# Modulation by quarters of the channels at first, the x norm summed in four token groups, two modulation chunks in the second norm's pause, and twelve raw weight slots late in a hybrid attention / pooling / convolution layer

## The chip, the cores and the metric

The kernel runs on all 8 cores of one Trainium2 chip. No core talks to another: each computes its own slice of the tokens and reads all the weights. The metric is the device time of the slowest core, in microseconds. A core has five engines that run side by side: TensorE (PE, matrix products into PSUM), VectorE (DVE), ScalarE (ACT), GpSimd (POOL) and SyncE (SP), which here issues nearly all DMAs. Line numbers (L389) are those of the kernel before.

## The reference

One layer (D = 1024) over 1024 latent tokens with condition `c` and 256 context tokens with `c_ctx`:

```
m = silu(cond) @ w_mod + b_mod                       # 6 x 1024 per condition
shift1, scale1, gate1, shift2, scale2, gate2 = split(m, 6)
h = rmsnorm(x, norm1_g) * (1 + scale1) + shift1
q, k, v, p_in, c_in, g_in = split(h @ w_in)
y_a = attention(q, k, v) @ w_oa      # latent: 8 x 16 neighbourhood + 256 cached context keys
y_b = pool_mixer(p_in) @ w_ob        # centred means of 2, 4, 8, 16 tokens
y_c = conv_mixer(c_in) @ w_oc        # depthwise, width 31, layer norm
gates = sigmoid(g_in + b_gate)
x = x + gate1 * ((gates[0]*y_a + gates[1]*y_b + gates[2]*y_c) @ w_out)
h2 = rmsnorm(x, norm2_g) * (1 + scale2) + shift2
a, b = split(h2 @ w_gu, 2);  x = x + gate2 * ((silu(a) * b) @ w_down)
y = rmsnorm(x, final_g)
```

Outputs are y for both groups and the new context keys and values. All is float32.

## The kernel before

**Tokens.** A core owns 128 latent tokens (two grid rows) and 32 context tokens, NO = 160 in all. Keys and values are needed for a window of nine rows (576 latent tokens) and all 256 context tokens: T = 832 tokens, channels on the 128 partitions, in eight tiles `k` of 128 channels.

**Precision.** A product at float32 accuracy is made of parts that TensorE takes fast: a weight tile W is split into `hi` (a rounded copy, made by ACT in `upper`, L756) and `lo` = W - hi (made by DVE in `lower`, L1010), the activations likewise (`x_upper`, `x_lower`), and hi*hi + hi*lo + lo*hi is summed in PSUM. Some weights, those of the modulation and of the branches (`mod`, `mix`), are used unsplit, as plain float32.

**Weights.** They are laid out on the host as one stream of 172 *units* of 512 KB (128 x 1024), in the order UNITS. `load(u)` puts unit u into raw slot `u % 6`, once unit u - 6 has been split or used (L333). The split parts go round a ring of four. So SP can be at most six units ahead. SP issues in program order: a DMA that must wait holds back those behind it.

**Modulation.** The 6144 columns of `w_mod` come in 12 chunks of 512 columns (four tiles `m` of 128 channels), four units each. `mod_unit` (L407) multiplies with silu(c), which fills only 2 of 32 columns of the stationary operand, so four channel tiles are placed in the four column groups of the array; ACT copies the result out of PSUM (`copy_mod`, L772), TensorE transposes it (`mod_turn`, L415, four 128 x 128 transposes), DVE adds the four groups and the bias (`mod_sum`, L1021, L1025). The order of the chunks is scale1 first half, shift1 first half, scale1 second half, shift1 second half, then the rest. Eleven chunks are made before the attention; the last, the second half of gate2, has one unit ahead of the output projection and three in the pause of the second norm.

**Opening.** x arrives in four DMAs of two channel tiles. ACT squares all eight tiles (L766), DVE adds them in pairs (L1247), TensorE sums over channels with a matrix of ones (`sum_squares`, L424), ACT takes the root (L894), DVE the reciprocal `rstd`, 128 x 832, in two halves (L1250). DVE then scales four channel tiles (`x_scaled`, L1043), which needs chunk 0, and splits them (`x_lower`, L1037) after ACT (`x_upper`, L778), which needs chunk 1. The first three of eight key / value projections run together (`kv_together`, L438): for each channel tile k = 0 to 3 one step of each of the three, so that TensorE has work while chunks 2 and 3, which the other four channel tiles need, are still on their way. Then follow, for n = 0 to 7, the rest of projection n (four steps for n < 3, eight later), one modulation chunk, and for the values a transposition (`v_turn`, L484).

**Middle.** q, pooling and convolution inputs, then 24 gate projections in ten steps `s`, with the attention heads woven in: scores of head s (L530), maximum (DVE), exponential (ACT), transposition of the probabilities, values. The context tokens' softmax is normalised by DVE (`ctx_normalise`, L1125) and transposed by TensorE (`ctx_turn`, L557) in step 1. The convolution's 31 taps run on POOL and DVE.

**End.** Eight `mix` units (L617), eight `out` units (L389 and L390; per unit DVE adds the residual, L1065 and L1225, ACT squares it, L876, and TensorE sums it, `sum_own`, L633), the second norm (L880, L1234, L982, L1348), 44 `up` units, 22 `down` units, the final norm. In the out loop ACT splits the unit three ahead in the ring before it squares the residual: at m = 5 that is the first `up` unit, and DVE splits it before it makes residual 5.

Each engine's instructions are written out in a fixed order; waits are on semaphores only. The code of the functions that the change touches:

## Time and profile before

| | |
|---|---|
| time, median of 3 runs | 445.33 us (445.11 to 446.03) |
| the profiled execution | 448.8 us, span 447.0 us (core 3; the cores' spans go from 436.8 to 447.0) |
| busy on core 3 | PE 90%, PEld (TensorE's weight loads) 82%, DVE 68%, ACT 49%, POOL 29% |
| chain that ended last | PE 65%, DVE 16%, DMA 9%, ACT 5%, issue 4% |
| DMA | 99.44 MB, mean 222 GB/s |

A matmul of float32 data is recorded as two instructions. The granted clock is given as a share of TensorE's full clock: 1.00 is 2.4 GHz, 0.50 is 1.2 GHz. The page cuts the span into 40 slices; these show that TensorE is below 9 tenths in the first four slices (to 45 us), in slice 17 and in slices 25 to 27, and that the DMAs move little in slice 23:

```profile
PE   0576999999999999699899998879999999999993
PEclk9998999999999999699999999989999999999998
DMA  7989878975975869645445179647887777869601
GB/s 191 326 251 337 279 243 257 319 245 196 282 258 182 242 187 292 190 123 182 154 141 189 60 236 288 218 142 258 268 278 269 268 249 259 250 213 287 230 0 59
```

### The profile page before, as it was taken

To read this page: it belongs to the slowest core of one execution; us is meant where nothing else is said; L and a number is where in the kernel's file an instruction comes from. 1 tells how busy PE (TensorE), PEld (TensorE's weight loads), DVE (VectorE), ACT (ScalarE), POOL (GpSimd) and SP (SyncE) were. 2 spreads that over 40 slices of the span, in tenths; PEclk is the share of its full clock that TensorE was granted. 3 is DMA by queue.
4 is the path that set the end of the run, shared out by engine and by line. 5 is a ranking of instruction groups with operands and counts; after the bars stand their busy time and mean duration, and the time that the engine had idled before them with its cause. 6 is when DMAs were issued, how large, how long until landed. Compare 5 with 4: busy or idle time off the path is not lost.

```text
span 447.0 us, 7412 instructions; the slowest of 8 cores (436.8 to 447.0 us)
## 1 busy us (share of the span) xinstructions
PE 403.5 (90%) x2832; PEld 367.0 (82%) x2832; DVE 302.7 (68%) x555; ACT 220.9 (49%) x387; POOL 128.0 (29%) x164
## 2 busy tenths in 40 slices
PE   0576999999999999699899998879999999999993
PEld 0215667788899999699799997749999999999992
DVE  0488442421236999799888589687998888878763
ACT  4416152222235673654665637447657566665530
POOL 0000040000002039999700002443364444522210
PEclk9998999999999999699999999989999999999998
DMA  7989878975975869645445179647887777869601
GB/s 191 326 251 337 279 243 257 319 245 196 282 258 182 242 187 292 190 123 182 154 141 189 60 236 288 218 142 258 268 278 269 268 249 259 250 213 287 230 0 59
DMA packets 32130, 99.44 MB, mean 222 GB/s; under 512 B 4576, under 2 KB 7776, under 8 KB 32096
## 3 DMA queue, kind: packets, MB, share of 16 engines
q1 hardware_dynamic: 30944, 96.62, 67.2%
q10 hardware_dynamic: 1152, 2.36, 1.8%
q8 instruction: 22, 0.36, 0.3%
q14 instruction: 12, 0.10, 0.1%
HBM read 98.18 MB, written 0.79 MB: 221 GB/s over the span
## 4 chain that ended last, share of the span: by engine, by line
PE 65%; DVE 16%; DMA 9%; ACT 5%; issue 4%; SPq 0%; DVEq 0%; ACTq 0%
PE ps L389 22%; PE ps L438 16%; PE ps L390 9%; DMA w_raw<-weights_dram 7%; DVE w_lo L1010 6%; PE ps L407 4%; PE ps L501 4%; DMA x<-xT_dram 2%; ACT w_hi L756 2%; PE ps L617 2%; PE ps L502 1%; PE ps L424 1%; PE ps L415 1%; DVE conv_tap L1162 1%; PE ps L633 1%
## 5 line engine op out<-in xcount | busy, mean ns | idle before, releaser
L1010 DVE TENSOR_TENSOR w_lo<-w_raw,w_hi 128x1024 fp32r<-128x1024 f32 x116 | 144.8, 1252 | 37.3 <-ACT w_hi L756 36.7
L756 ACT ACTIVATE w_hi<-w_raw 128x1024 fp32r<-128x1024 f32 x116 | 120.7, 1055 | 54.8 <-PE ps L390 33.1
L389 PE MATMUL ps<-h_hi_lo,w_hi 128*128 128x320 f32 x352 | 92.5, 350 | 2.8 <-DVE h_hi_lo L1348 2.7
L390 PE MATMUL ps<-h_hi_lo,w_lo 128*128 128x160 f32 x352 | 83.7, 238 | 0.0
L389 PEld LDWEIGHTS ps<-h_hi_lo,w_hi 128*128 128x128 f32 x352 | 67.0, 190 | 4.1 <-issue 3.5
L390 PEld LDWEIGHTS ps<-h_hi_lo,w_lo 128*128 128x128 f32 x352 | 68.2, 194 | 0.0
L438 PE MATMUL ps<-x_hi_lo,w_hi 128*128 128x416 f32 x256 | 61.0, 360 | 3.2 <-DVE x_hi_lo L1037 3.2
L501 PE MATMUL ps<-x_mixers_hi_lo,w_hi 128*128 128x320 f32 x224 | 61.5, 357 | 0.0
L438 PEld LDWEIGHTS ps<-x_hi_lo,w_hi 128*128 128x128 f32 x256 | 47.9, 192 | 8.0 <-issue 6.0
L502 PE MATMUL ps<-x_mixers_hi_lo,w_lo 128*128 128x160 f32 x224 | 53.5, 239 | 0.0
L389 PE MATMUL ps<-hidden_hi_lo,w_hi 128*128 128x320 f32 x176 | 46.2, 348 | 0.0
L502 PEld LDWEIGHTS ps<-x_mixers_hi_lo,w_lo 128*128 128x128 f32 x224 | 44.1, 197 | 0.0
L501 PEld LDWEIGHTS ps<-x_mixers_hi_lo,w_hi 128*128 128x128 f32 x224 | 43.6, 194 | 0.6
L390 PE MATMUL ps<-hidden_hi_lo,w_lo 128*128 128x160 f32 x176 | 41.5, 236 | 0.0
L438 PE MATMUL ps<-x_hi_lo,w_lo 128*128 128x416 f32 x128 | 34.8, 353 | 0.0
L390 PEld LDWEIGHTS ps<-hidden_hi_lo,w_lo 128*128 128x128 f32 x176 | 33.6, 191 | 0.0
L389 PEld LDWEIGHTS ps<-hidden_hi_lo,w_hi 128*128 128x128 f32 x176 | 33.0, 187 | 0.0
L407 PE MATMUL ps<-w_raw,silu_c_stack 128*32 128x512 f32 x192 | 29.9, 604 | 3.1 <-DMA w_raw<-weights_dram 3.1
L1467 POOL TENSOR_TENSOR up_rows<-up_rows 128x160 f32<-128x160 f32 x22 | 16.8, 765 | 50.3 <-DVE up_rows L1065 50.2
L1457 POOL TENSOR_SCALAR x_normed<-x_own,gain 128x128 f32<-128x128 f32 (+1 forms) x16 | 10.6, 671 | 63.9 <-DVE x_own L1225 63.9
L1469 POOL TENSOR_TENSOR up_rows<-up_rows 128x160 f32<-128x160 f32 x22 | 26.7, 1215 | 1.7
L1021 DVE TENSOR_REDUCE mod<-ps 128x8 f32<-128x32 f32 x12 | 2.3, 190 | 35.5 <-PE ps L415 35.5
(182 smaller groups left out, 655.5 us busy)
## 6 DMA issues: line engine op xcount, KB each, us to landing
w_raw<-weights_dram SPq DMA_DIRECT2D x172, 512.0 KB, 5.3
x<-xT_dram SPq DMA_DIRECT2D x4, 832.0 KB, 12.0
bias<-rpb_dram ACTq DMA_DIRECT2D x8, 288.0 KB, 4.4
x_own<-xT_dram SPq DMA_DIRECT2D x1, 640.0 KB, 6.8
yT_dram<-x_normed SPq DMA_DIRECT2D x4, 160.0 KB, 2.1
past_k<-past_kT_dram SPq DMA_DIRECT2D x1, 512.0 KB, 11.0
...
```

Source lines behind the costliest of these rows:

```text
L389: mm(out[:, 0:2 * NO], wh, rows[:, 0:2 * NO], start=first, stop=False)
L390: return mm(out[:, 0:NO], wl, rows[:, 0:NO], start=False, stop=last)
L407: m = mm(ps[at:at + GROUP, bank_of("mod", q), :], stack[:, k, :], raw[:, u % RAW, 512 * x:512 * (x + 1)], start=(k < GROUPS), stop=(k >= K ...
L438: m = mm(ps[:, bank + c, 0:HALF], w, X[:, a, k, c * HALF:(c + 1) * HALF], start=(k == 0 and part_ == 0), stop=(k == KD - 1 and part_ == 2))
L501: mm(out.rearrange("p (a n) -> p a n", a=2), wh, xm[:, k, :, own], start=(k == 0), stop=False)
L502: m = mm(out[:, 0:NO], wl, xm[:, k, 0, own], start=False, stop=(k == KD - 1))
L617: m = mm(ps[:, bank + b, 0:NO], raw[:, u % RAW, tile(k)], rows[:, i, :], start=(i == 0), stop=(i == n - 1))
L756: nc.scalar.activation(hi[:, slot(u), :], raw[:, u % RAW, :], ACT.Copy).then_inc(hi_ready, 1)
L1010: nc.vector.tensor_tensor(lo[:, slot(u), :], raw[:, u % RAW, :], hi[:, slot(u), :].bitcast(F32), ALU.subtract).then_inc(lo_ready, 1)
L1457: m = nc.gpsimd.tensor_scalar(xn2[:, k, a:b], x1[:, k, a:b], gain[:, 1, k, j:j + 1], 0.0, ALU.mult, ALU.add)
L1467: nc.gpsimd.tensor_tensor(rows[:, 3, :], rows[:, 0, :], rows[:, 1, :], ALU.mult).then_inc(up_step, 1)
L1469: nc.gpsimd.tensor_tensor(rows[:, 3, :], rows[:, 3, :], rows[:, 2, :], ALU.mult).then_inc(up_step, 1)
```

## The change

Five things are changed.

1. **Chunks.** There are 14 chunks. The first four are two tiles wide (256 columns, two units each: scale1 tiles 0-1, shift1 0-1, scale1 2-3, shift1 2-3), the other ten four tiles wide. The first two channel tiles of x can be scaled and split after two chunks of two units, the next two after two more. `kv_together` is rewritten in that order.
2. **x norm.** ACT squares the even tiles, DVE the odd ones (no additions); TensorE sums all eight, each in four groups of 208 tokens that stand in the four column groups of the array, into one PSUM tile 128 x 208. Root and reciprocal are taken on 128 x 208. Four matmuls with a stationary matrix that has a single row of ones (`pick`) spread the result to all partitions (`spread_rstd`), and ACT copies it (`copy_rstd`). The first x DMA is issued ahead of the constants, and the identity matrix behind x.
3. **Pause of the second norm.** The last two chunks, both of gate2, are left for it: one unit ahead of the output projection, seven in the pause.
4. **Raw slots.** From unit U_LATE (three before the first `mix` unit) on, the stream goes round 12 slots: the six of before and six that lie over x, V and the convolution's rows. The first late one waits for the last attention values (`valued`), the fifth for the convolution's result (`yc_ready`).
5. **Context transposition.** `ctx_turn` is moved from step 1 (after its second gate unit) to step 2 (after the first), and ACT's copy with it.

```diff
-MOD_ORDER = (2, 0, 3, 1, *range(4, CHUNKS))
-EARLY = 5
+MODS = [(8, 2), (0, 2), (10, 2), (2, 2), (12, 4), (4, 4)] + [(_m, 4) for _m in range(16, 6 * KD, 4)]
+CHUNKS = len(MODS)
+EARLY = 6
...
-UNITS = chunk(0) + chunk(1) + KV[:TOGETHER] + chunk(2) + chunk(3)
-UNITS += chunk(EARLY - 1) + chunk(EARLY) + chunk(EARLY + 1)
+UNITS = chunk(0) + chunk(1) + KV[0:2] + chunk(2) + [KV[2]] + chunk(3) + chunk(4) + chunk(5)
+UNITS += chunk(EARLY) + chunk(EARLY + 1) + chunk(EARLY + 2)
...
-UNITS += [("mod", CHUNKS - 1, 0)] + [("out", m, 0) for m in range(KD)] + [("mod", CHUNKS - 1, r) for r in range(1, 4)]
+UNITS += [("mod", CHUNKS - 2, 0)] + [("out", m, 0) for m in range(KD)] + chunk(CHUNKS - 2)[1:] + chunk(CHUNKS - 1)
...
+U_LATE = U_MIX - 3
+RAW_SLOT = [u % RAW for u in range(NU)]
+for _u in range(U_LATE, NU):
+    _v = (_u - U_LATE) % (RAW + LATE)
+    RAW_SLOT[_u] = (U_LATE + _v) % RAW if _v < RAW else _v
...
+                    if before is not None:
+                        sp.wait_ge(*(low_at(before) if is_split(before) else done(before)))
+                    if u == U_LATE + RAW:
+                        sp.wait_ge(valued, PAIRS)
+                    if u == U_LATE + RAW + 4:
+
+                        sp.wait_ge(yc_ready, 1)
...
+                def sum_squares(k):
...
+                    for g in range(GROUPS):
+                        at = GROUP * g
+                        m = mm(ps[at:at + GROUP, 0, 0:QT], ones[:, 0:GROUP], x_sq[:, k, g * QT:(g + 1) * QT],
+                               start=(k == 0), stop=(k == KD - 1), tile_position=(0, at))
...
+                def spread_rstd():
...
+                    for c in range(2):
+                        for g in (2 * c, 2 * c + 1):
+                            m = mm(ps[:, 2 + c, (g - 2 * c) * QT:(g - 2 * c + 1) * QT], pick[:, g, :], root[:, :], start=True, stop=True, skip_group_check=True)
...
+                    together(0, [0])
+                    together(1, [0])
+                    mod_units(2, range(2))
+                    together(0, [1])
+                    mod_turn(2)
+                    together(1, [1])
+                    together(0, [2])
+                    mod_units(3, range(2))
+                    together(1, [2])
+                    mod_turn(3)
+                    mod_units(4, range(2))
+                    together(2, [0, 1])
+                    mod_units(4, range(2, 4))
+                    together(2, [2])
+                    mod_turn(4)
+                    together(3, [0])
+                    mod_units(5, range(2))
+                    together(3, [1, 2])
+                    mod_units(5, range(2, 4))
+                    mod_turn(5)
...
-                        if n == 1 and s == 1:
+                        if n == 0 and s == 2:
                             ctx_turn()
...
+                x_scaled(0)
+                x_scaled(1)
                 mod_sum(1)
...
+                lower(kv_unit(0))
+                x_lower(0)
+                x_lower(1)
+                lower(kv_unit(1))
+                mod_sum(2)
+                norm_gain(0, SCALE1, "norm1_g", 2, range(2, 4))
+                dve.wait_ge(gain_ready, 2)
+                x_scaled(2)
+                x_scaled(3)
+                lower(kv_unit(2))
+                mod_sum(3)
```

DVE in the opening, from the first gain on. `x` is the normed input, `mod` the modulation, `x_hi_lo` its split form, `w_lo` the low part of a projection's weights. Before:

```order
L1032 SCALAR_TENSOR_TENSOR gain<-mod,cols 128x8 [waits mod_ready]
L1043 SCALAR_TENSOR_TENSOR x<-x,gain,x_rstd 128x576 [waits gain_ready,x_rstd_ready]
...
L1021 TENSOR_REDUCE mod<-ps 128x8 [waits mod_turned]
L1025 TENSOR_TENSOR mod<-mod,cols 128x8 [waits mod_read]
L1010 TENSOR_TENSOR w_lo<-w_raw,w_hi 128x1024 [waits w_hi_ready]
L1037 SCALAR_TENSOR_TENSOR x_hi_lo<-x,mod,x_hi_lo 128x576 [waits xh_ready]
```

After:

```order
L1091 SCALAR_TENSOR_TENSOR gain<-mod,cols 128x4 [waits mod_ready]
L1102 SCALAR_TENSOR_TENSOR x<-x,gain,x_rstd 128x576 [waits gain_ready,x_rstd_ready]
...
L1096 SCALAR_TENSOR_TENSOR x_hi_lo<-x,mod,x_hi_lo 128x256
L1069 TENSOR_TENSOR w_lo<-w_raw,w_hi 128x1024 [waits w_hi_ready]
L1080 TENSOR_REDUCE mod<-ps 128x4 [waits mod_turned]
L1084 TENSOR_TENSOR mod<-mod,cols 128x4 [waits mod_read]
L1091 SCALAR_TENSOR_TENSOR gain<-mod,cols 128x4 [waits mod_ready]
L1102 SCALAR_TENSOR_TENSOR x<-x,gain,x_rstd 128x576 [waits gain_ready]
...
L1069 TENSOR_TENSOR w_lo<-w_raw,w_hi 128x1024 [waits w_hi_ready]
L1080 TENSOR_REDUCE mod<-ps 128x4 [waits mod_turned]
```

Two tiles are scaled before the first split instead of four; the third projection's weights (the last `w_lo` row) are split behind the scaling of tiles 2 and 3, which waits for a transposition that TensorE makes after a step of the second projection.

TensorE from the last `out` product to the first `up` product. L633 (after: L683) sums the squares, L407 (after: L436) is a modulation unit. Before:

```order
L390 MATMUL ps<-merged_hi_lo,w_lo 128x160
L633 MATMUL ps<-x_squared,ones 128x160 [waits x1_squared]
L407 MATMUL ps<-w_raw,silu_c_stack 32x512 [waits raw_in1]
...
L633 MATMUL ps<-x_squared,ones 128x160 [waits x1_squared] x2
L407 MATMUL ps<-w_raw,silu_c_stack 32x512 [waits raw_in2]
...
L407 MATMUL ps<-w_raw,silu_c_stack 32x512 [waits raw_in3]
...
L389 MATMUL ps<-h_hi_lo,w_hi 128x320 [waits h2_ready,w_lo_ready]
```

After:

```order
L417 MATMUL ps<-merged_hi_lo,w_lo 128x160
L683 MATMUL ps<-x_squared,ones 128x160 [waits x1_squared]
L436 MATMUL ps<-w_raw_late,silu_c_stack 32x512 [waits raw_in8]
...
L436 MATMUL ps<-w_raw_late,silu_c_stack 32x512 [waits raw_in9]
...
L683 MATMUL ps<-x_squared,ones 128x160 [waits x1_squared]
L436 MATMUL ps<-w_raw_late,silu_c_stack 32x512 [waits raw_in10]
...
L683 MATMUL ps<-x_squared,ones 128x160 [waits x1_squared]
L436 MATMUL ps<-w_raw_late,silu_c_stack 32x512 [waits mix_read,mod_read,raw_in11]
...
```

Seven modulation units stand there instead of three: three ahead of the last sum of squares (before: one), four behind it (before: two).

## Rows read from the trace of the kernel before

**Rows 1.** Stretches of core 3: busy us (instructions) by engine, clock, DMA share, GB/s.

```profile
core 3: us, PE busy (x) PEld busy (x) DVE busy (x) ACT busy (x) POOL busy (x), PEclk, DMA share, GB/s
...
37.70:41.10 3.40, 3.33 (x10) 3.21 (x11) 3.40 (x5) 3.40 (x7) 0.00 (x0) 0.51 1.02 322
...
181.00:187.80 6.80, 5.34 (x21) 5.06 (x21) 5.49 (x14) 3.14 (x7) 6.38 (x11) 0.50 0.53 167
...
268.00:286.40 18.40, 17.13 (x125) 15.76 (x124) 14.79 (x27) 9.66 (x15) 6.83 (x10) 1.00 0.94 305
...
300.40:303.90 3.50, 3.50 (x15) 3.50 (x16) 2.53 (x10) 3.47 (x12) 0.00 (x0) 0.51 1.02 418
306.00:440.00 134.00, 133.06 (x1037) 132.82 (x1036) 108.53 (x155) 78.51 (x116) 52.31 (x52) 1.00 0.69 224
```

**Rows 2.** Instructions in order, opening: start, us, engine, line, count, idle time before.

```profile
16.76 6.32 PE L424 MATMUL ps<-x_squared,ones 128*128 128x416 f32 x12 [16.76 <-DVE x_squared L1247]
...
23.06 5.37 DVE L1250 RECIPROCAL x_rstd<-x_root 128x416 f32<-128x416 f32 x2 [2.13 <-ACT x_root L894]
...
29.68 4.59 DVE L1043 SCALAR_TENSOR_TENSOR x<-x,gain,x_rstd 128x576 f32<-128x576 f32 x8
...
35.15 1.16 ACT L778 ACTIVATE x_hi_lo<-x,mod 128x576 fp32r<-128x576 f32 x2
35.27 1.22 DVE L1010 TENSOR_TENSOR w_lo<-w_raw,w_hi 128x1024 fp32r<-128x1024 f32 x1 [0.31 <-ACT w_hi L756]
...
36.42 1.21 DVE L1037 SCALAR_TENSOR_TENSOR x_hi_lo<-x,mod,x_hi_lo 128x576 fp32r<-128x576 f32 x2
...
37.77 0.69 PE L438 MATMUL ps<-x_hi_lo,w_hi 128*128 128x416 f32 x1 [3.23 <-DVE x_hi_lo L1037]
```

**Rows 3.** The same view, end of the first projection and first chunk behind it.

```profile
58.65 1.92 PE L407 MATMUL ps<-w_raw,silu_c_stack 128*32 128x512 f32 x16
...
67.61 1.05 PE L407 MATMUL ps<-w_raw,silu_c_stack 128*32 128x512 f32 x4 [0.48 <-DMA w_raw<-weights_dram]
...
68.59 0.66 PE L415 MATMUL ps<-ident,mod_rows 128*128 128x128 f32 x4
...
69.08 0.60 PE L484 MATMUL ps<-ident,v_rows 128*128 128x128 f32 x4
```

**Rows 4.** The same view, around the context transposition.

```profile
182.46 1.11 PE L557 MATMUL ps<-ident,ctx_prob 128*128 128x128 f32 x4 [4.33 <-DVE ctx_prob L1125]
...
185.69 0.69 DVE L1110 CUSTOM_DVE_ANT_0 prob<-ps,bias 128x512 f32<-128x512 f32 x1 [0.49 <-PE ps L531]
...
188.78 0.49 DVE L1065 TENSOR_REDUCE gates<-ps 128x160 f32<-128x320 f32 x1 [1.72 <-PE ps L502]
```

**Rows 5.** The same view, last attention values, then the end of the out units.

```profile
245.98 0.37 PE L584 MATMUL ps<-ctx_prob_T,v 128*64 128x32 f32 x8
...
286.39 1.06 ACT L756 ACTIVATE w_hi<-w_raw 128x1024 fp32r<-128x1024 f32 x1 [4.29 <-DMA w_raw<-weights_dram]
...
287.72 0.54 PE L633 MATMUL ps<-x_squared,ones 128*128 128x160 f32 x2 [1.10 <-ACT x_squared L876]
289.25 0.39 PE L389 MATMUL ps<-merged_hi_lo,w_hi 128*128 128x320 f32 x1 [0.99 <-DVE residual_rows L1065]
...
292.31 0.81 PE L633 MATMUL ps<-x_squared,ones 128*128 128x160 f32 x2
```

**Rows 6.** The same view, second norm's pause.

```profile
295.05 1.06 PE L407 MATMUL ps<-w_raw,silu_c_stack 128*32 128x512 f32 x8
298.77 0.38 PE L389 MATMUL ps<-h_hi_lo,w_hi 128*128 128x320 f32 x1 [2.65 <-DVE h_hi_lo L1348]
```

**Rows 7.** The chain of waits, in order of time: start us, us, what.

```profile
55.34 3.39 PE ps L438 x18
```

**Rows 8.** Waits of PE up to 320 us on core 5: us, times, longest.

```profile
PE ps L389 <- DVE residual_rows L1065: 0.5, 1, 0.5
```

**Rows 9.** One core of the answer on spans: span, mean granted clock.

```profile
core 6: 444.0 us, clock 0.966
```

232 lines of the change are left out of this document (121 added, 111 removed).

## The prediction

> **What bounds the kernel now.** I read the page's busy shares first: TensorE 90%, DVE 68%. The reader should then look for the places where TensorE is not full. In the page's slices 5 to 16 (45 to 179 us) it stands at 9 tenths or more, and from 306 to 440 it is full (133.06 of 134.00 us) [rows 1]. Work taken out there is won; the rest is decided in four places.
> (a) The opening. The first product starts at 37.77 [rows 2]; from there TensorE is busy until 67.1, then a modulation unit waits for its DMA, and the first value transposition is at 69.08 [rows 3].
> (b) TensorE waits 4.33 us for the context softmax; the clock is at 0.50 behind it, and DVE, the busier engine there, loses 0.49 and 1.72 us [rows 1, 4].
> (c) In the out units ACT waits 4.29 us for the first `up` unit's weights; TensorE stands 1.10 and 0.99 us, and the last out unit takes 292.31 - 289.25 = 3.06 us instead of the 2.1 of one at full clock, since the clock falls [rows 5].
> (d) In the second norm's pause TensorE is idle 2.65 us and then at clock 0.51 for 3.5 us [rows 1, 6].
>
> **The change part by part.** All times are those of core 3, the slowest in the profiled execution.
>
> *Opening, up to the first gain.* The last x arrives about 1 us earlier (one DMA of 832 KB starts two issues sooner; an estimate). Squares by two engines end about 18.2. The old sums start at 16.76 and take 6.32 us for 12 instructions of 416 columns, 0.53 each [rows 2]; the new ones have 208 columns in four column groups. If the groups run side by side, the last tile costs 0.53 us, if one after the other 2.1. The trace has such a pattern: a chunk of 16 instructions of 512 columns in column groups takes 1.92 us, 0.12 each [rows 3], so side by side it is. Sum ready at about 19.3. The reciprocal shrinks from 5.37 to a quarter, 1.34 [rows 2]; with a root of about 0.5, chunk 0's transposition, the spreading (8 instructions of 208 columns, 1.4 to 2.1 us) and two copies, `rstd` stands at S = 24.4. Before, the scaling began at 29.68. So S is 5.3 us earlier (3.5 to 6).
>
> *From S to the first value transposition.* Steps: one projection step takes 1.13 us at full clock (18 instructions, three steps, in 3.39 [rows 7]), x_scaled of a tile 4.59/4 = 1.15, x_upper 1.16, x_lower 1.21, w_lo 1.22 [rows 2], mod_sum with gain 0.5 to 0.6, a two-tile chunk about 0.95 (half of 1.92 [rows 3]).
> - Two scaled, sum, w_lo, x_lower: S + 5.2, first product. That is 29.6 against 37.77, over 8 us earlier.
> - Second x_lower, w_lo of the second projection, its step, transposition of chunk 2: S + 10.9, of which 1.1 because TensorE starts at half clock after its wait, as at 37.70 to 41.10 [rows 1].
> - DVE: sum, two scaled, w_lo of the third projection: S + 15.1. TensorE has one step left in that time and waits about 3 us.
> - A step, chunk 3, a step, transposition, sum: 3.9, with half clock 5.0: S + 20.1.
> - x_upper, x_lower: S + 22.5. TensorE waits 2 us again.
> - Two steps, half of chunk 4, a step, half, transposition, sum: S + 27.7.
> - TensorE: three steps, chunk 5, copy, transposition, sum, 6.8 (DVE's four scaled tiles, 4.6, lie beside it): S + 34.5.
> - x_upper, x_lower: S + 36.9; a third wait of 3 us.
> - Four steps (4.6, DVE's rate, with 0.5 for the clock) and chunk 6 (1.92): S + 43.4 = 67.8.
> Before this point stood at 69.08 [rows 3]. What is left behind it until the pause is the same on both sides (five chunks, the same steps), because one chunk has gone to the pause. So the opening, with the moved chunk in it, is worth 1.3 us. The 8 us of the first product are mostly given back: four rounds from TensorE to ACT to DVE and back stand one behind the other where before TensorE had work throughout. Without any loss of clock it is 4.0 (2.7 more); with twice the half-clock time, -2.9, as worked out under the slower rival.
>
> The Trainium skill (TensorE: Matmul & The Clock Gate, HAM oscillation) says that a kernel whose matmul bursts are parted by idle waits is thrown back to half clock again and again. By that rule all three new waits would be followed by slow steps; the trace agrees for single waits (3.23 us idle, then clock 0.51; 4.33 us, then 0.50 [rows 1, 2, 4]).
>
> *Context transposition.* One step later the normalised rows are ready, so TensorE can go on with head 2's scores. DVE's two waits, 0.49 + 1.72 = 2.2 us, are the most that can come back [rows 4]. What is late next is ACT: the weights' upper part behind the exponential of head 2. I keep 1.2 (0 to 2.2).
>
> *Late slots.* The 2.09 us of idle TensorE and the 0.96 us lost to the clock in the last out unit [rows 5], 3.1 in all, hang on the first `up` unit being there by about 282.1, when ACT wants it (286.39 - 4.29). The loads can start when the last values are done, 246.35 [rows 5]; until then `mix` unit 3 and those behind it wait; the first `up` unit is then the 22nd. A unit at the 305 GB/s of 268.0 to 286.4, where the DMA share is 0.94 [rows 1], takes 524,288 / 305,000 = 1.72 us: 22 of them and about 1 us to start give 285.2, 3.1 us late instead of 4.3. At the 418 GB/s of 300.4 to 303.9 [rows 1] it is 1.25 us and no wait. On core 5, with a smaller delay, TensorE lost 0.5 us at this place [rows 8]. So 0.8 to 3.1 us; I take 2.2. SP's wait for `valued` holds back nothing that is needed: `mix` 3 is used at about 257.
>
> The Trainium skill (HBM Reference, Specifications) gives a core about 358 GB/s when both of its pair stream. By it a unit takes 1.46 us, the first `up` unit is there at about 279.5, and the whole 3.1 us come back. In this trace the stretch with 305 GB/s is fully busy and lower.
>
> *Pause.* Seven units instead of three, about 0.5 us each: three ahead of the last sum, whose input takes about 1.7 us from the end of the last out product, so it is not late; four (2.0 us) fill most of the 2.65 [rows 6]. The pause is as long as before; DVE and ACT set it. Half clock after it costs half of 3.5 us [rows 1]; I give half of that back, with 0.2 for the sums: 1.0 (0 to 2).
>
> *One more transposition in the up stage*, 0.66 us [rows 3], where TensorE is full [rows 1]: -0.6. ACT's and DVE's part is hidden: DVE is busy 108.53 of 134 us there.
>
> **Sum** on core 3: 1.3 + 1.2 + 2.2 + 1.0 - 0.6 = 5.1, 447.0 to 441.9. Core 6, at 444.0 [rows 9], has less to win in the out units (0.5): 3.4, to 440.6. So the slowest core comes to 441.9 and the profiled execution, 1.8 above its span, from 448.8 to 443.7. The three timed runs have a median of 445.33, 3.5 below the profiled execution. If their slowest core was like core 3, they go to 440.2; if it was like core 6, to 441.9. I forecast 441.0.
>
> **Rivals.**
> 1. *The early start carries through.* Waits of 2 to 3 us do not cost the clock, and the DMAs run at 350 GB/s or more. For it: the 0.48 us for a DMA at 67.61 cost none [rows 3]. Against: 3.23 us did [rows 1, 2]. Opening 4.0, late 3.1: 445.3 - (4.0 + 1.2 + 3.1 + 1.0 - 0.6) = 436.6; with core 6's share instead 438. Say 437.3.
> 2. *The late slots bring nothing*, since the DMAs are the bound: seven more units have to come between the last values and the first `up` unit than before. For it: share 0.94 in 268.0 to 286.4 [rows 1]. Against: they are idle in slice 23 of the page (60 GB/s), which is now used. Late 0.5, opening 0.3: 445.3 - (0.3 + 1.2 + 0.5 + 0.6 - 0.6) = 443.3.
> 3. *No change.* The opening loses 1.5 and the rest gives 1.5 or 2: 445.
> 4. *Slower: half clock through the together part.* Each of the three new waits is followed by 6.8 us at 0.50, as the one at 181.0 to 187.8 was [rows 1], not by 3.4. Two thirds of TensorE's work there is on the path: 3 x 3.4 x 2/3 = 6.8 us lost instead of the 2.7 counted, so the opening loses 2.8. If then the pause's clock is not won either and the DMA share is 0.5: -2.8 + 0.6 + 0.5 - 0.6 = -2.3, 447.6. It decides once the opening loses more than about 1.5 us, since the rest would then give 0.5.
>
> **How the numbers follow.** Forecast 0.50 (its own range 438.8 to 443.0), rival 1 0.15, rival 2 0.15, no change 0.09, slower 0.11. Faster by over 0.2% (about 0.9 us, what a measurement of this kernel can tell) 0.80, within 0.09, slower 0.11. The range takes in rivals 1 and 2 and leaves out the slower case and the far end of rival 1: 436.5 to 445.5.
>
> **What would show it.** First product at about 30 instead of 37.77, but the first value transposition at 66 to 69.5; DVE's sums of the modulation waiting for TensorE's transpositions, TensorE for `x_hi_lo` three times. Reciprocal of 208 columns at 1.3 us. No wait of TensorE for `ctx_prob`. ACT's wait for `w_raw` in the out units under 3 us, the clock at 1.00 there; four units inside the pause. It would be wrong if the value transposition stood before 65 or behind 71, or if TensorE waited for DMAs in the mix or out units.

## The result: slower by 1.8%, and the profile after

The changed kernel takes 453.93 us (median of four runs, 453.31 to 455.37) against 445.68 (445.11 to 446.55) for the kernel before in the same session. The ratio is 1.0178, 95% interval 1.0149 to 1.0207: 8.2 us slower, where 4 us faster was forecast. The range that I gave, 436.5 to 445.5, does not hold it. In some executions the cores of one die are granted a lower clock and the time is longer; such executions are left out of the ratios, and the run chunks_early, which has only two others, is given by two times instead of a median.

The page of the profiled execution after (453.6 us, span 451.8, core 3; the cores' spans go from 443.8 to 451.8), its slices for TensorE, the clock and the DMAs:

```profile
PE   1667869989989999989989998979999999999993
PEclk9768998999999999989999999999999999999997
DMA  8976783986895777845543499959977877876001
GB/s 236 330 262 170 212 269 82 279 247 173 259 280 177 243 237 244 247 151 189 167 141 95 170 303 334 355 181 309 355 273 276 275 259 255 255 225 232 0 1 58
```

TensorE now starts in the first slice, but slices 2 to 7 (11 to 79 us) read 6, 6, 7, 8, 6, 9 where before there were 5, 7, 6, 9, 9, 9. In slices 24 to 26 the DMAs stand at 9 tenths, at 303 to 355 GB/s.

The easiest comparison is by stretches of the program. The table has the median of the eight cores, in us, worked out from the starts of the first instruction of each kind (for a product, its weight load) in the traces; "-" is a difference of two starts. Medians of stretches do not add up exactly to the median of the last instruction.

| | before | after |
|---|---|---|
| first projection product | 37.4 | 30.3 |
| first value transposition | 67.7 | 73.5 |
| - to the first product of q | 70.3 | 71.2 |
| first scores - first mix unit | 82.7 | 81.9 |
| first out product - reciprocal of the second norm | 23.5 | 25.3 |
| that reciprocal - last instruction | 152.1 | 151.4 |
| last instruction | 442.2 | 448.3 |

So the first product comes 7 us earlier (8 were forecast), and the first value transposition 6 us later. What lies between them is read from TensorE's instructions. The instructions of TensorE after, core 3 (columns: start, us, engine, line, instruction, idle time before and what ended it); L480 is a projection step, L436 a modulation unit:

```profile
30.73 1.72 PE L480 MATMUL ps<-x_hi_lo,w_hi 128*128 128x416 f32 x4 [3.08 <-DVE x_hi_lo L1096]
...
42.69 1.03 PE L480 MATMUL ps<-x_hi_lo,w_hi 128*128 128x416 f32 x4 [3.05 <-DVE w_lo L1069]
43.54 0.87 PE L480 MATMUL ps<-x_hi_lo,w_lo 128*128 128x416 f32 x2
44.34 1.93 PE L436 MATMUL ps<-w_raw,silu_c_stack 128*32 128x256 f32 x16
...
51.08 1.02 PE L480 MATMUL ps<-x_hi_lo,w_hi 128*128 128x416 f32 x4 [1.92 <-DVE x_hi_lo L1096]
...
62.69 0.66 PE L446 MATMUL ps<-ident,mod_rows 128*128 128x128 f32 x4 [0.74 <-ACT mod_rows L823]
66.29 1.03 PE L480 MATMUL ps<-x_hi_lo,w_hi 128*128 128x416 f32 x4 [2.94 <-DVE x_hi_lo L1096]
...
74.41 0.66 PE L534 MATMUL ps<-ident,v_rows 128*128 128x128 f32 x4
```

Behind the first product TensorE waits 3.05 + 1.92 + 0.74 + 2.94 = 8.65 us (before: the 0.48 of [rows 3]). The stretches of the same core show the second loss (columns as in [rows 1]):

```profile
16.30:26.40 10.10, 8.46 (x58) 4.56 (x58) 3.72 (x7) 2.60 (x5) 0.00 (x0) 0.50 0.97 333
...
29.90:36.70 6.80, 5.97 (x28) 4.40 (x28) 2.95 (x5) 1.45 (x3) 0.00 (x0) 0.50 0.68 222
...
43.60:46.90 3.30, 3.30 (x21) 1.52 (x20) 0.00 (x0) 0.38 (x1) 0.00 (x0) 0.50 0.51 159
...
67.50:70.80 3.30, 3.30 (x12) 3.14 (x11) 2.11 (x4) 0.69 (x2) 1.07 (x2) 0.50 0.03 14
```

The clock is at 0.50 (1.2 GHz) behind the waits of 3.08, 3.05 and 2.94 us, and not behind those of 1.92 and 0.74: 5.97 + 3.30 + 3.30 = 12.6 us of busy TensorE, of which half, 6.3 us, is lost. Before, one stretch of 3.4 us stood there [rows 1]. All eight cores show the same waits of 3.0, 1.9, 0.7 and 2.9 us behind the first product, and each has a stretch of 3.4 us at 0.50 behind the 3.0 and the 2.9 and none behind the other two. From the first product to the transposition that is 43.7 us = 28.7 of work at full clock (what is left when the other two are taken off) + 8.7 of waits + 6.3 of clock; before, 31.3 = 29.1 + 0.5 + 1.7.

The other places that the prediction speaks of, core 3 after: the context's transposition, the end of the out units and the pause (they answer to [rows 4], [rows 5] and [rows 6]):

```profile
191.26 0.65 PE L607 MATMUL ps<-ident,ctx_prob 128*128 128x128 f32 x4
...
291.58 1.06 ACT L807 ACTIVATE w_hi<-w_raw 128x1024 fp32r<-128x1024 f32 x1 [4.05 <-DMA w_raw<-weights_dram]
...
292.92 0.54 PE L683 MATMUL ps<-x_squared,ones 128*128 128x160 f32 x2 [0.86 <-ACT x_squared L931]
294.44 0.38 PE L416 MATMUL ps<-merged_hi_lo,w_hi 128*128 128x320 f32 x1 [0.99 <-DVE residual_rows L1124]
...
296.54 0.47 PE L683 MATMUL ps<-x_squared,ones 128*128 128x160 f32 x2
...
303.58 0.38 PE L416 MATMUL ps<-h_hi_lo,w_hi 128*128 128x320 f32 x1 [1.80 <-DVE h_hi_lo L1413]
```

The wait of 4.33 us at the context is gone, but TensorE now waits longer for ACT's exponentials there. Its waits for `prob` on core 3, before and after (what waited for whom, us, times, longest):

```profile
PE ps L530 <- ACT prob L834: 1.8, 1, 1.8
```

```profile
PE ps L580 <- ACT prob L889: 4.2, 3, 1.9
```

On the eight cores these waits are 0.9 to 2.1 us before and 4.2 to 6.3 after, so more than half of what is won goes into them. ACT's wait for the first `up` unit is nearly what it was, 4.05 against 4.29, with the same two stalls of TensorE behind it (0.86 and 0.99 us, before 1.10 and 0.99). The last out unit takes 2.10 us (294.44 to 296.54) instead of 3.06, since the clock stays at 1.00. In the pause TensorE is idle 1.80 us instead of 2.65.

### The profile page after: what moved, and what is told of

The parts are those of the page before. It is cut to its first block, busy times and chain, and to the rows that moved or that the text cites. A ratio compares the mean times of both kernels' runs of the same rounds, so it can differ in the third digit from the quotient of the medians.

```text
span 451.8 us, 7606 instructions; the slowest of 8 cores (443.8 to 451.8 us)
## 1 busy us (share of the span) xinstructions
PE 404.7 (90%) x2924; PEld 367.4 (81%) x2924; DVE 297.0 (66%) x558; ACT 216.8 (48%) x386; POOL 131.2 (29%) x169
## 4 chain that ended last, share of the span: by engine, by line
PE 62%; DVE 18%; DMA 8%; ACT 6%; issue 4%; SPq 1%; DVEq 0%; ACTq 0%
PE ps L416 21%; PE ps L480 15%; PE ps L417 8%; DMA w_raw<-weights_dram 8%; DVE w_lo L1069 6%; PE ps L436 4%; PE ps L551 3%; PE ps L667 3%; ACT w_hi L807 2%; PE ps L552 1%; PE ps L446 1%; PE ps L629 1%; DVE x L1102 1%; DVE gates L1124 1%; DVE x_hi_lo L1096 1%
## 5 line engine op out<-in xcount | busy, mean ns | idle before, releaser
L1069 DVE TENSOR_TENSOR w_lo<-w_raw,w_hi 128x1024 fp32r<-128x1024 f32 x81 | 101.0, 1252 | 56.7 <-ACT w_hi L807 56.5
L807 ACT ACTIVATE w_hi<-w_raw 128x1024 fp32r<-128x1024 f32 x81 | 84.0, 1054 | 62.9 <-DMA w_raw<-weights_dram 36.9
L416 PE MATMUL ps<-h_hi_lo,w_hi 128*128 128x320 f32 x352 | 91.4, 346 | 2.8 <-DVE h_hi_lo L1413 1.8
L480 PE MATMUL ps<-x_hi_lo,w_hi 128*128 128x416 f32 x256 | 63.0, 370 | 12.5 <-DVE x_hi_lo L1096 7.9
L416 PEld LDWEIGHTS ps<-h_hi_lo,w_hi 128*128 128x128 f32 x352 | 66.0, 187 | 4.3 <-issue 2.7
L417 PEld LDWEIGHTS ps<-h_hi_lo,w_lo 128*128 128x128 f32 x352 | 67.1, 191 | 0.0
L480 PEld LDWEIGHTS ps<-x_hi_lo,w_hi 128*128 128x128 f32 x256 | 48.9, 198 | 18.2 <-issue 6.5
L1069 DVE TENSOR_TENSOR w_lo<-w_raw_late,w_hi 128x1024 fp32r<-128x1024 f32 x35 | 43.2, 1237 | 10.4 <-ACT w_hi L807 10.0
L807 ACT ACTIVATE w_hi<-w_raw_late 128x1024 fp32r<-128x1024 f32 x35 | 36.5, 1055 | 17.0 <-PE ps L417 17.0
L480 PE MATMUL ps<-x_hi_lo,w_lo 128*128 128x416 f32 x128 | 35.9, 363 | 0.0
L1529 POOL TENSOR_SCALAR x_normed<-x_own,gain 128x128 f32<-128x128 f32 (+1 forms) x16 | 10.7, 678 | 57.6 <-DVE x_own L1284 57.6
```

The costliest lines, as they stand in the source:

```text
L416: mm(out[:, 0:2 * NO], wh, rows[:, 0:2 * NO], start=first, stop=False)
L417: return mm(out[:, 0:NO], wl, rows[:, 0:NO], start=False, stop=last)
L480: m = mm(ps[:, bank + c, 0:HALF], w, X[:, a, k, c * HALF:(c + 1) * HALF], start=(k == 0 and part_ == 0), stop=(k == KD - 1 and part_ == 2))
L807: nc.scalar.activation(hi[:, slot(u), :], raw_of(u), ACT.Copy).then_inc(hi_ready, 1)
L1069: nc.vector.tensor_tensor(lo[:, slot(u), :], raw_of(u), hi[:, slot(u), :].bitcast(F32), ALU.subtract).then_inc(lo_ready, 1)
L1529: m = nc.gpsimd.tensor_scalar(xn2[:, k, a:b], x1[:, k, a:b], gain[:, 1, k, j:j + 1], 0.0, ALU.mult, ALU.add)
```

## The experiments

The kernels were run in three groups, each beside the kernel before, which took 446.45 us in the first (median of 13 runs), 446.71 in the second (12) and 446.94 in the third (7), and 445.68 beside the changed kernel itself. So times of different groups can be compared to about 1 us only; the ratios are each to the kernel before of the same group. The stretches of each run, as in the table above:

| run | us | first product | transposition | - q | scores - mix | out - reciprocal |
|---|---|---|---|---|---|---|
| before | 446.5 | 37.4 | 67.7 | 70.3 | 82.7 | 23.5 |
| changed kernel | 453.9 | 30.3 | 73.5 | 71.2 | 81.9 | 25.3 |
| filled_waits | 452.0 | 29.9 | 68.4 | 71.8 | 82.3 | 25.4 |
| chunks_early | 445.3, 443.0 | 31.4 | 62.8 | 71.9 | 82.9 | 26.7 |
| halves | 447.7 | 36.1 | 64.2 | 72.1 | 82.0 | 26.0 |
| one_chunk | 459.3 | 30.2 | 73.4 | 77.6 | 82.0 | 22.5 |
| one_chunk_no_late | 461.7 | 30.8 | 74.2 | 78.5 | 81.8 | 24.2 |
| up_first_loads | 451.9 | 30.2 | 73.9 | 71.8 | 82.3 | 23.6 |
| ctx_back | 456.5 | 29.8 | 73.1 | 71.7 | 82.8 | 26.6 |
| both_orders | 442.2 | 31.5 | 63.3 | 71.2 | 82.1 | 23.6 |
| both_sum_first | 439.2 | 30.6 | 62.6 | 71.4 | 81.9 | 22.5 |
| both_sum_kv | 438.4 | 30.5 | 61.8 | 71.5 | 81.9 | 22.5 |

### The opening: TensorE's order alone (chunks_early)

```diff
-UNITS = chunk(0) + chunk(1) + KV[0:2] + chunk(2) + [KV[2]] + chunk(3) + chunk(4) + chunk(5)
+UNITS = chunk(0) + chunk(1) + [KV[0]] + chunk(2) + [KV[1]] + chunk(3) + [KV[2]] + chunk(4) + chunk(5)
...
+                    mod_units(2, range(2))
                     pe.wait_ge(rstd_ready, 2)
                     together(0, [0])
+                    mod_turn(2)
+                    mod_units(3, range(2))
                     together(1, [0])
-                    mod_units(2, range(2))
+                    mod_turn(3)
                     together(0, [1])
-                    mod_turn(2)
+                    mod_units(4, range(2))
                     together(1, [1])
                     together(0, [2])
-                    mod_units(3, range(2))
+                    mod_units(4, range(2, 4))
                     together(1, [2])
...
```

> The changed kernel with only the order of the opening altered: chunk 2 is computed ahead of the first projection step, chunk 3 behind the first step, chunks 4 and 5 further ahead, and the weight stream in that order; ACT's and DVE's instructions stay as they are. Theory A (gaps): the opening's loss (first value transposition 74.41 on core 3, against 68.98 before) is TensorE's 8.65 us of waits behind the first product and the half clock behind each of them (13.6 us at 0.50). Then the transposition comes at 59 to 63 us on core 3 and the time falls by 10 to 14, to 440 to 444. Rival B (DVE or the DMAs bound the opening whatever TensorE's order is): the transposition stays at 71 or later, and the time at 451 to 454.

Measured: 445.31 and 443.04 us, and the transposition at 61.75 on core 3 (median 62.8). TensorE on core 3 from the first product to that point, by waits (what waited for whom, us, times, longest):

```profile
PE ps L480 <- DVE x_hi_lo L1095: 1.2, 2, 0.7
PE ps L446 <- ACT mod_rows L822: 0.8, 1, 0.8
PE ps L436 <- DMA w_raw<-weights_dram: 0.6, 1, 0.6
```

The same stretch, columns as in [rows 1]:

```profile
30.20:61.70 31.50, 30.03 (x172) 21.07 (x172) 18.75 (x38) 11.23 (x21) 3.10 (x3) 0.97 0.79 256
```

Theory A holds for the opening, with the transposition in its range; the time fell by 8.6 and 10.9 us instead of 10 to 14, and the late part is slower here (26.7 against 25.3). ACT and DVE do the same instructions in the same order; only the chunks, and their units in the weight stream, come before the steps that do not need them, and 10.7 us of the opening are back (median), 4.9 more than before the change had. Rival B is out: neither DVE nor the DMAs bound the opening. The row shows one more thing: the DMAs moved 256 GB/s; in the changed kernel's opening (30.70 to 74.40) they moved 185. That is the same 8.1 MB in 31.5 and in 43.7 us. The stream is at most six units ahead, and SP waits there mostly for slots that TensorE has yet to free (29.5 us in the changed kernel), so when TensorE waits, the stream waits too.

### The opening: waits or clock (filled_waits)

```diff
+                def fill(bank, reads, count=2):
+
+                    pe.wait_ge(mod_read, reads)
+                    for _ in range(count):
+                        mm(ps[:, bank, 0:HALF], ones[:, :], x_sq[:, 0, 0:HALF], start=True, stop=True, skip_group_check=True)
...
                 def kv_together():
 
+                    fill(6, 1)
...
                     together(1, [1])
+                    fill(7, 2)
                     together(0, [2])
...
+                    fill(7, 4)
                     together(2, [0, 1])
...
                     mod_turn(5)
+                    fill(6, 5)
```

> The changed kernel with TensorE's four waits of the opening filled: two products of 416 columns (about 2 us at half clock, 1 to 1.5 at full) into a free PSUM bank ahead of the first product, of the third projection's first step, of step 2 and of the last four steps; their results are not used. Nothing else moves, so the waits for DVE stay, only the clock can change. Theory A (the clock is the larger part of the miss: 6.4 us lost to half clock against 2.7 counted): the half-clock stretches behind the first product go, the first value transposition comes 3 to 5 us earlier (69.5 to 71.5 on core 3, was 74.4) and the time is 448.5 to 451. Rival B (the steps at half clock are hidden behind DVE's chain of waits, which sets the end): transposition at 73.5 or later, time 453 to 455.

Measured: 452.02 us, ratio 1.0110 (1.0073 to 1.0146) to the kernel before, where the changed kernel has 1.0178. Core 3, first the stretch from 36.00 (columns as in [rows 1]), then in order of time the last wait with its filling (L507) and what stands behind it:

```profile
36.00:69.20 33.20, 28.95 (x168) 18.59 (x166) 16.71 (x35) 9.51 (x19) 3.08 (x3) 1.00 0.68 206
```

```profile
59.57 1.56 PE L507 MATMUL ps<-x_squared,ones 128*128 128x416 f32 x4
62.67 1.02 PE L480 MATMUL ps<-x_hi_lo,w_hi 128*128 128x416 f32 x4 [1.54 <-DVE x_hi_lo L1106]
...
69.23 0.65 PE L544 MATMUL ps<-ident,v_rows 128*128 128x128 f32 x4
```

From 36.00 on the clock is 1.00, and the transposition comes at 69.23 instead of 74.41 (median 68.4 instead of 73.5): 5.1 us, with every wait for DVE still there. Work that nobody uses made the kernel 2 to 3 us faster; the interval of the ratio only just misses that of the changed kernel. The theory's 448.5 to 451 us was not reached. Of the 5.1 us 0.4 are an earlier first product; from there to the transposition the median core needs 38.5 us instead of 43.3, where the other order (chunks_early) needs 31.4. So the clock alone is about two fifths of what the other order brings there, 4.7 of 11.8 us; the larger part is the waits themselves. Of the 5.1 us 3.3 are left at the last instruction (448.3 to 445.0), the rest went in the stretches behind (0.6 ahead of q, 0.4 ahead of the mix units).

### The opening with the old chunks (halves)

```diff
-MODS = [(8, 2), (0, 2), (10, 2), (2, 2), (12, 4), (4, 4)] + [(_m, 4) for _m in range(16, 6 * KD, 4)]
+MODS = [(8, 4), (0, 4), (12, 4), (4, 4)] + [(_m, 4) for _m in range(16, 6 * KD, 4)]
...
-EARLY = 6
+EARLY = 4
...
-                    together(0, [0])
-                    together(1, [0])
+                    together(0, [0, 1, 2])
                     mod_units(2, range(2))
-                    together(0, [1])
+                    together(1, [0, 1])
+                    mod_units(2, range(2, 4))
...
-                mod_units(0, range(2))
-                mod_turn(0)
+                mod_units(0, range(4))
                 spread_rstd()
                 mod_units(1, range(2))
+                mod_turn(0)
+                mod_units(1, range(2, 4))
                 mod_turn(1)
...
```

> The changed kernel with the old chunks of four tiles in the opening (12 chunks) and the old order of the first three projections; the new norm in four token groups, the two chunks in the pause, the late slots and the moved context transposition are kept. Theory A (the quarters' order makes the gaps): first product at about 35 (chunk 1's units land at about 30), no wait of TensorE over 0.7 us behind it, transposition at 64 to 66, time 443 to 446. Rival B (the loss is the norm's or the DMAs'): transposition at 69 or later, time 449 or more. Rival C (the quarters are innocent, the late part loses all): time within 2 us of the changed kernel's 453.9.

Measured: 447.68 us, ratio 1.0026 (0.9999 to 1.0053), the first product at 36.1 and the transposition at 64.2. The quarters with their order cost some 6 to 7 us against the halves. But the time does not come down to the 443 to 446 of theory A, since the late part is still worse than before (26.0 against 23.5). The run also shows what the faster norm is worth alone: the first product moves from 37.4 to 36.1 only. DVE on core 3, from the reciprocal on:

```profile
19.55 1.45 DVE L1297 RECIPROCAL x_root<-x_root 128x208 f32<-128x208 f32 x1 [2.07 <-ACT x_root L941]
27.78 0.19 DVE L1071 TENSOR_REDUCE mod<-ps 128x8 f32<-128x32 f32 x1 [6.77 <-PE ps L446]
...
28.49 4.59 DVE L1093 SCALAR_TENSOR_TENSOR x<-x,gain,x_rstd 128x576 f32<-128x576 f32 x8
```

The reciprocal is done at 21.0, and the scaling starts at 28.49 (before: 29.68 [rows 2]), since DVE waits 6.77 us for the transposition of chunk 0. That chunk has four units here (TensorE needs 4.79 us for them), and this edit puts its transposition behind two units of chunk 1 (2.04 us) as well; a transposition ahead of these two was not tried. With the small chunks of chunks_early the first product comes at 31.4, so the early norm pays with small chunks, and without the order that this kernel gave them.

### The late part: one chunk in the pause, with and without the late slots

The first edit puts chunk 12 back ahead of the attention:

```diff
-UNITS += [("mod", CHUNKS - 2, 0)] + [("out", m, 0) for m in range(KD)] + chunk(CHUNKS - 2)[1:] + chunk(CHUNKS - 1)
+UNITS += [("mod", CHUNKS - 1, 0)] + [("out", m, 0) for m in range(KD)] + chunk(CHUNKS - 1)[1:]
...
-                mod_units(CHUNKS - 2, range(1, 3))
+                mod_units(CHUNKS - 1, range(1, 2))
                 sum_own(KD - 2, x1_squared, x1_summed)
-                mod_units(CHUNKS - 2, range(3, 4))
                 sum_own(KD - 1, x1_squared, x1_summed)
-                mod_units(CHUNKS - 1, range(4))
+                mod_units(CHUNKS - 1, range(2, 4))
...
```

> The changed kernel with one chunk in the pause again (one unit ahead of the output projection, three in the pause); the other chunk goes back ahead of the attention. Theory A: seven modulation units ahead of the first up unit in the stream make it as late as before (it lands 17.1 us behind the first out product, before 17.4), so that the late slots' gain is eaten. Then, with four units fewer ahead of it, it lands about 6 us earlier, ACT does not wait for it, and the stretch from the first out product to the norm's reciprocal falls from 25.3 (median of the cores) to 22 to 23; with 2.6 us more work ahead of the attention the time is 452.5 to 454.5. Rival B (the late slots are bound by the wait for the values and bring nothing): the stretch stays at 25, the time goes to 456.

The second takes the twelve slots away as well:

```diff
-RAW, LATE, RING = 6, 6, 4
+RAW, LATE, RING = 6, 0, 4
...
-                    if u == U_LATE + RAW:
-                        sp.wait_ge(valued, PAIRS)
-                    if u == U_LATE + RAW + 4:
-
-                        sp.wait_ge(yc_ready, 1)
...
```

> As the run with one chunk in the pause, and without the late raw slots: six slots throughout, as before the change. The difference of the two is what twelve slots are worth. Theory A: the first up unit lands 4 to 6 us later than with twelve slots, as in the kernel before, ACT waits 3 to 4 us for it again, the stretch from the first out product to the reciprocal is 23 to 25, and the time is 1 to 2 us above that with the slots. Rival B: no difference within 0.5 us.

Measured: 459.27 us (ratio 1.0280, 1.0243 to 1.0318) and 461.74 (1.0330, 1.0287 to 1.0372). The first `up` unit lands this long after the first out product (median of the cores): before 15.7 us, changed kernel 16.5, one chunk 10.8, one chunk without late slots 16.5. ACT's waits in the out stage of core 3, with one chunk and the slots, then without the slots:

```profile
ACT x_squared L928 <- DVE x_own L1279: 6.9, 8, 1.7
...
ACT w_hi L804 <- PE ps L417: 0.7, 2, 0.5
```

```profile
ACT x_squared L922 <- DVE x_own L1273: 5.1, 7, 1.0
ACT w_hi L798 <- DMA w_raw<-weights_dram: 3.9, 3, 3.3
```

Theory A holds for the late part in both: the slots bring the unit 5.7 us earlier, ACT's wait is gone, and the stretch falls from 24.2 to 22.5 (the intervals of the two times overlap). With seven modulation units ahead of the first `up` unit instead of three that gain is used up: the unit lands at 16.5 again, and the stretch is 25.3. The time, however, came out wrong by 5 us: I expected 452.5 to 454.5. The missing time stands ahead of q, where one chunk more (1.9 us, and 0.7 for its transposition) takes 6.4 us more, and between q and the first scores, 27.6 us instead of 25.8. The stretches of core 3 from the transposition on (after, then with one chunk), and TensorE's waits in the latter:

```profile
74.40:148.20 73.80, 70.67 (x424) 61.00 (x421) 20.67 (x43) 18.25 (x36) 2.71 (x2) 1.00 0.78 236
```

```profile
73.30:155.00 81.70, 75.43 (x445) 63.15 (x441) 18.92 (x44) 21.20 (x42) 1.15 (x1) 0.98 0.79 231
```

```profile
PE ps L551 <- DVE w_lo L1064: 2.8, 1, 2.8
PE ps L480 <- DVE w_lo L1064: 1.9, 1, 1.9
PE ps L534 <- ACT v_rows L851: 1.6, 1, 1.6
```

The low parts `w_lo` and, on ACT, `v_rows` stand behind a weight that is not there yet. The DMAs are not full (0.79), and SP waits 60.7 us for slots. So one more chunk costs more than its own work here; by how much the order of the stream and the six slots are to blame was not tested.

### The late part: which units are loaded first (up_first_loads)

```diff
-UNITS += [("mod", CHUNKS - 2, 0)] + [("out", m, 0) for m in range(KD)] + chunk(CHUNKS - 2)[1:] + chunk(CHUNKS - 1)
-for _j in range(HT):
-    UNITS += [("up_a", _j, 0), ("up_b", _j, 0)]
+UNITS += [("mod", CHUNKS - 2, 0)] + [("out", m, 0) for m in range(KD)]
+UP = [(kind, _j, 0) for _j in range(HT) for kind in ("up_a", "up_b")]
+PAUSE = chunk(CHUNKS - 2)[1:] + chunk(CHUNKS - 1)
+FIRST.update({u: len(UNITS) + n for n, u in enumerate(PAUSE + UP)})
+UNITS += UP[:AHEAD] + PAUSE + UP[AHEAD:]
...
```

> The changed kernel with the stream's order altered at one place: the first three up units are loaded ahead of the seven modulation units of the pause; the engines' order stays. Theory A: the first up unit lands 9 to 11 us earlier against the first out product (was 17.1 behind it), ACT's 4.05 us wait for it goes, the stretch from the first out product to the reciprocal falls from 25.3 to 21.5 to 23 (median of the cores), and the time from 453.9 to 450.5 to 452.5. Rival B: the modulation units now come too late for the pause and hold up the last sums; the stretch stays at 25 or over, and so the time at 453.5 or over.

Measured: 451.88 us, ratio 1.0102 (1.0048 to 1.0156). The first `up` unit lands 5.5 us after the first out product, ACT's wait for a weight is gone, and the stretch is 23.6 us on each of the eight cores. That is less than the 25.3, but not the 22.5 of one chunk; rival B (the modulation units are late) is out. The missing 1.2 us is taken up by both_sum_first. The time is in the forecast range, but its interval still touches that of the changed kernel, and the last instruction of the median core of the profiled execution has not moved (448.5 against 448.3): 0.4 us went ahead of the transposition, 0.6 ahead of q, 0.4 ahead of the mix units and 0.4 behind the reciprocal.

### The context's transposition back (ctx_back)

```diff
-                        if n == 0 and s == 2:
+                        if n == 1 and s == 1:
                             ctx_turn()
...
-                        if n == 1 and s == 2:
+                        if n == 0 and s == 2:
                             ctx_copy()
```

> The changed kernel with the context's transposition and copy back in step 1. Between the first scores and the first mix unit the changed kernel needs 81.9 us (median of the cores), the kernel before 82.7. Theory A: the move is what made this difference: 82.5 to 83.5 us again, TensorE waits about 4 us for the normalised rows, and the time is 454.2 to 455.5. Rival B: the difference is another part's, the stretch stays within 0.2 us of 81.9 and the time within 0.5 of 453.9.

Measured: 456.51 us, ratio 1.0193 (1.0145 to 1.0241), the stretch at 82.8 again instead of 81.9. TensorE waits 4.3 us for the normalised rows again. The move is worth about 0.9 us on the median core (3.3 us on core 3 between before and after, 85.2 against 81.9, since that core also lost clock there [rows 1, 4]). In the time the two ratios, 1.0193 and 1.0178, lie only 0.7 us apart and their intervals overlap; the out stage is longer here (26.6 against 25.3), which this edit does not touch.

### Both orders together, and the last sum (both_orders, both_sum_first, both_sum_kv)

> The order of the opening of the earlier run (chunks 2 and 3 ahead) and the first three up units ahead of the pause's modulation units, together. In the run with the opening alone the stretch from the first out product to the reciprocal was 26.7 us (median), the first up unit being still later. Theory A: the stretch falls to 22 to 23.5, and the time from about 444.3 to 440.5 to 442, below the kernel before. Rival B: the DMAs are the bound of the late part, whatever is loaded first: stretch over 25, time 443.5 or over.

Measured: 442.22 us, ratio 0.9878 (0.9835 to 0.9921), transposition at 63.3, out to reciprocal 23.6. Theory A: the stretch is 23.6 on all eight cores although the DMAs of core 3 are full (share 1.00, 325 GB/s from 248 to 284 us), so with this order of loading their rate does not bound the late part. What is left in the pause, from the last square (L931) to the reciprocal (L1292) on core 3; L437 is a modulation unit, L683 the sum of squares:

```profile
286.17 0.34 ACT L931 ACTIVATE x_squared<-x_own 128x160 f32<-128x160 f32 x1 [1.71 <-DVE x_own L1283]
286.29 0.54 PE L683 MATMUL ps<-x_squared,ones 128*128 128x160 f32 x2
286.76 1.05 PE L437 MATMUL ps<-w_raw,silu_c_stack 128*32 128x512 f32 x4
287.74 0.54 PE L683 MATMUL ps<-x_squared,ones 128*128 128x160 f32 x2
288.75 1.16 DVE L1292 RECIPROCAL rstd<-rstd 128x160 f32<-128x160 f32 x1 [1.47 <-ACT rstd L935]
```

The square is done at 286.51, but the unit that stands ahead of the last sum starts at 286.76, and the sum only at 287.74. So the next edit:

```diff
-                mod_units(CHUNKS - 2, range(3, 4))
                 sum_own(KD - 1, x1_squared, x1_summed)
+                mod_units(CHUNKS - 2, range(3, 4))
                 mod_units(CHUNKS - 1, range(4))
```

> The run with both orders, and in the pause the last sum of squares directly behind the one before it: two modulation units ahead of the two sums and five behind, instead of two, a sum, one, a sum, four. Theory A (a single modulation unit between the sums takes 1.0 us from start to the next start, and the last square is ready 0.25 us before it starts): the last square to the reciprocal takes 1.4 us instead of 2.58, the stretch from the first out product to the reciprocal 22.45 instead of 23.64, time 440.8 to 441.4 (442.2 before). Rival B (the five units behind the sums are then late for the first up product): the stretch falls, but TensorE's wait for the normed rows, 1.8 us, is replaced and the time stays at 442.2.

Measured: 439.18 us, ratio 0.9841 (0.9798 to 0.9883), the stretch at 22.46 (expected 22.45). The same place:

```profile
281.85 0.34 ACT L931 ACTIVATE x_squared<-x_own 128x160 f32<-128x160 f32 x1 [1.71 <-DVE x_own L1283]
281.98 0.81 PE L683 MATMUL ps<-x_squared,ones 128*128 128x160 f32 x4
282.72 2.77 PE L437 MATMUL ps<-w_raw,silu_c_stack 128*32 128x512 f32 x20
```

Two sums in a row, 1.2 us less. The time fell by more than I expected (3.0 us against 1.2); the other 1.8 us are spread over all stretches (0.7 at the transposition, 0.2 ahead of the mix units), and the two intervals overlap, so I do not explain them. Last, the fourth projection's weights ahead of chunk 8:

```diff
-UNITS += chunk(EARLY) + chunk(EARLY + 1) + chunk(EARLY + 2)
+UNITS += chunk(EARLY) + chunk(EARLY + 1) + [KV[TOGETHER]] + chunk(EARLY + 2)
...
```

> As the last one, and in the weight stream the fourth projection's unit is loaded ahead of chunk 8 instead of behind it. ACT waits 7.0 us for this unit (80.30 on core 3), and the value transposition behind ACT waits 1.3 to 1.6 us on TensorE. Theory A: both waits go, the stretch from the first value transposition to q falls from 71.3 (median) to 69.8 to 70.5, and the time by 0.7 to 1.4 against the last one. Rival B: chunk 8 comes as much later, TensorE waits for its units instead, and the stretch stays at 71 or over.

Measured: 438.41 us, ratio 0.9805 (0.9769 to 0.9841), the stretch 71.5 (71.4 without the edit). Neither theory as written: on core 4 the wait of 1.6 us for `v_rows` is gone, and TensorE waits 2.3 us for a `w_lo` instead. The edit moves the wait; the 0.8 us in the time lie within the intervals. This version, or the one before it, beats the kernel before by 7 to 9 us and the changed kernel by about 15.

## Why the prediction was wrong, by its own steps

**The opening** was the step that failed: +1.3 us forecast (-2.9 to 4.0), -5.3 measured on core 3 (69.08 to 74.41, -5.8 on the median core), outside even the bounds. The order of events was right: first product at 30.73 (forecast 29.6), then waits of TensorE for `w_lo` and `x_hi_lo`, and the early start given back. Of the 6.6 us between forecast and measurement the clock is 3.6, the start 1.1 and small pieces 1.9.
- *The clock*, 2.7 us counted, 6.3 measured. I gave 1.1 for the start, 1.1 for the second round, 0.5 for the last. The traced stretches are 6.8 us at 0.50 behind the first wait and 3.4 behind the second and the last. My own rows had both sizes [rows 1]; I took the small one, and not even all of the 1.7 us that it loses, for the forecast, and left the other for the slower rival. The Trainium skill (TensorE: Matmul & The Clock Gate, HAM oscillation), which I had weighed and not followed, describes matmul bursts parted by DMA waits of about 3 to 5 us, each of them thrown back to half clock. The trace agrees for the waits of 3.08, 3.05 and 2.94 us, which 0.50 followed each time; behind the one of 1.92 us the clock stayed at 1.00.
- *The start S*, 25.5 instead of 24.4. The spreading took 2.98 us instead of 1.4 to 2.1, because the clock was 0.50 from 16.3 to 26.4, although TensorE was busy for 8.46 of 10.10 us. On core 1, where that stretch ended at 20.4, the same eight instructions took 1.57. Core 3, then core 1:

```profile
21.94 2.98 PE L467 MATMUL ps<-x_root,pick_group 128*128 128x208 f32 x8
```

```profile
21.64 1.57 PE L467 MATMUL ps<-x_root,pick_group 128*128 128x208 f32 x8
```

- *The small pieces.* The three waits that the text names, 3, 2 and 3 us, came as 3.05, 1.92 and 2.94; one of 0.74 for `mod_rows` was not foreseen. From the first product on the sum has 38.2 us; without 2.7 for the clock and 8 for these waits it leaves 27.5 for work, and 28.7 was measured.

**"What is left behind it is the same on both sides"** did not hold either: 0.9 us more to q (3.3 on core 3), a term put at nothing. TensorE waits there for `v_rows` (1.2 to 1.6 us on cores 0, 3 and 5) and on two of these for `w_lo` (0.8 and 1.5), behind weights that come late; I had looked for DMA waits in the mix and out units only. The waits of the opening are not the cause: chunks_early and halves, without them, need 71.9 and 72.1 us for this stretch. In every changed kernel 25 units have landed at the first value transposition, before 27.5 (medians of the cores), while the fourth projection's weights are the 32nd unit in both orders. Why the stream stands lower was not tested, and loading this unit earlier (both_sum_kv) gained nothing.

**Context**: +1.2 forecast (0 to 2.2). The wait for the normalised rows went, as forecast, and ACT was late next, as forecast. Core 3, for which the forecast was made, won 3.3 us, more than the bound: the clock at 0.50 behind the old wait, which I had listed, was not in the term. The median core won 0.8 to 0.9. That the forecast lies between the two is not a confirmation of its size.

**Late slots**: +2.2 forecast on core 3 (0.8 to 3.1). The first `up` unit lands 17.1 us after the first out product instead of 17.4, and ACT waits 4.05 instead of 4.29; TensorE's two stalls shrink by 0.24 us. My own sum had the unit 3.1 us late, which gives back 1.2; I put 2.2. The 22 units were counted rightly and so was their rate (21 units in 34.96 us, 1.66 each, against 1.72), but the first late unit lands at 256.60, 4.8 us behind the last values instead of 2.7. From there on the DMAs of core 3 are full (columns as in [rows 1]):

```profile
256.60:291.50 34.90, 33.66 (x246) 32.11 (x245) 27.58 (x50) 14.64 (x27) 6.81 (x10) 1.00 1.00 329
```

The 0.96 us of clock in the last out unit did come back on core 3, while the stalls to which I had tied it stayed: that was luck, and cores 1, 4 and 7 still have stretches of 0.50 near this place, from 296.9, 297.4 and 301.7 us on. On the median core, where before the unit came at 15.7, it now comes at 16.5. What I missed is that the order of loading was free: the seven units of the pause need not stand ahead of the unit that ACT waits for. Rival 2 (the late slots bring nothing, 443.3) named the result of this part and its reason, full DMAs and seven more units; what it did not see is that another order of loading takes the wait away at the same rate.

**Pause**: +1.0 forecast. The clock part came: no half-clock stretch behind the pause on core 3, and on the median core the stretch behind the reciprocal is 0.7 us shorter in spite of the added transposition (on core 3 it is the same, 151.4). The other part did not: "three ahead of the last sum ... so it is not late" was wrong by 1.2 us, since I counted 0.5 us a unit, the rate of units in a row, and a single unit ahead of a full-width product takes 1.0 from start to start. Together with the late `up` units, out to reciprocal became 1.8 us longer on the median core (0.7 shorter on core 3) instead of some 2 shorter.

**The sum.** The slower rival (447.6, chance 0.11) had the mechanism, half clock behind each new wait, and its opening at -2.8; the measured one is twice that. On core 3 the stretches give 5.3 + 3.3 - 3.3 - 0.7 = 4.6 us, and its span grew by 4.8, where 5.1 less were forecast. The medians of the cores give 5.8 + 0.9 - 0.8 + 1.8 - 0.7 = 7.0, the last instruction of the median core is 6.1 later, and the time of the slowest core 8.2. These differ because the profiled execution of before, 448.8, was a long one of its kernel, on the core with the longest out stretch of the eight (26.6 us, the others 22.9 to 24.9) and one of the two longest at the context (85.2); the gains that I read from it were not there on the others.
